# Forgetting attention in rounds of two query units, with scores a group ahead and value products a group behind

**Profiler page.** The page is one execution under the profiler, slowest core; times in us unless marked ns, Lnnn a source line. Parts: engine busy times, 40 slices in busy tenths (PEclk is TensorE's granted clock), DMA queues, the critical chain, the costliest instruction groups (busy, mean ns, idle before and its releaser), DMA issues.

```text
span 1796.7 us, 31195 instructions
## 1 busy us (share of the span) xinstructions
PE 1747.7 (97%) x12293; PEld 1681.6 (94%) x12293; DVE 1235.6 (69%) x1919; ACT 626.4 (35%) x1214; POOL 668.5 (37%) x471
## 2 busy tenths in 40 slices
PE   7999999999998999999999988999999999999997
PEld 7999999888878999989999988999999999999997
DVE  6788563676776466544465489877777777699685
ACT  4210013565651111141002335444444444434343
POOL 4554344333354567322233223555554445000000
PEclk9999999999999999999999999999999999999999
DMA  8634728675734544265536331222222221998252
GB/s 275 183 123 132 232 98 256 167 190 137 186 88 151 124 106 100 83 193 207 195 113 200 99 108 37 74 90 90 74 73 72 73 73 53 344 342 288 91 195 90
DMA packets 249314, 260.68 MB, mean 145 GB/s; under 512 B 50673, under 2 KB 202973, under 8 KB 248722
## 3 DMA queue, kind: packets, MB, share of 16 engines
q1 hardware_dynamic: 235042, 227.49, 42.4%
q10 hardware_dynamic: 14128, 31.21, 4.9%
HBM read 178.09 MB, written 76.09 MB: 141 GB/s over the span
## 4 chain that ended last, share of the span: by engine, by line
PE 56%; DVE 6%; issue 2%; DMA 2%; ACT 1%; POOL 1%; SPq 0%; POOLq 0%; ACTq 0%; DVEq 0%
PE bank L156 52%; DMA act_raw<-act_scratch 1%; PE bank L1940 1%; PE bank L1958 1%; PE bank L1960 1%; DMA gate<-gate_scratch 1%; DVE merged L2245 1%; DVE x_forms L3032 0%; DVE prod L2238 0%; PE bank L1959 0%; DVE conv L3112 0%; DVE xt L3002 0%; POOL up_forms L2596 0%; PE bank L1925 0%; DVE y L3215 0%
## 5 line engine op out<-in xcount | busy, mean ns | idle before, releaser
L156 PE MATMUL bank<-act_hi,w_hi 128*128 128x364 f32 (+1 forms) x1296 | 438.4, 338 | 2.8 <-PEq L86 1.5
L156 PE MATMUL bank<-act_lo,w_hi 128*128 128x364 f32 (+1 forms) x1296 | 426.3, 329 | 0.0
L156 PE MATMUL bank<-act_hi,w_lo 128*128 128x364 f32 (+1 forms) x1296 | 425.7, 329 | 0.0
L156 PE MATMUL bank<-x_forms,up_forms 128*128 128x272 f32 x1848 | 258.3, 289 | 3.6 <-DVE part_v L3080 2.0
L156 PEld LDWEIGHTS bank<-act_hi,w_hi 128*128 128x128 f32 x1296 | 244.1, 188 | 16.3 <-issue 10.4
L156 PEld LDWEIGHTS bank<-x_forms,up_forms 128*128 128x128 f32 x1848 | 242.2, 188 | 4.7 <-DVE up_forms L3064 2.3
L156 PEld LDWEIGHTS bank<-act_lo,w_hi 128*128 128x128 f32 x1296 | 244.2, 188 | 0.6
L156 PEld LDWEIGHTS bank<-act_hi,w_lo 128*128 128x128 f32 x1296 | 243.8, 188 | 0.0
L156 PE MATMUL bank<-act_form,down_form 128*128 128x272 f32 x1848 | 233.4, 288 | 3.5 <-DVE y_t L3188 1.8
L156 PEld LDWEIGHTS bank<-act_form,down_form 128*128 128x128 f32 x1848 | 231.7, 188 | 4.4 <-DVE y_t L3188 2.3
L2596 POOL TENSOR_TENSOR up_forms<-up_w_raw,up_forms 128x512 fp32r<-128x512 f32 x60 | 88.1, 1469 | 190.8 <-ACT up_forms L2811 190.8
(11 more groups left out here) (350 smaller groups left out, 2985.6 us busy)
## 6 DMA issues: line engine op xcount, KB each, us to landing
down_raw<-in_w_down SPq DMA_DIRECT2D x121, 256.0 KB, 4.5
w_raw<-in_w_in SPq DMA_DIRECT2D x44, 512.0 KB, 5.1
up_w_raw<-in_w_up SPq DMA_DIRECT2D x44, 512.0 KB, 4.6
gate<-gate_scratch ACTq DMA_DIRECT2D x24, 544.0 KB, 3.7
act_scratch<-ffn_act SPq DMA_DIRECT2D x22, 544.0 KB, 4.9
act_raw<-act_scratch SPq DMA_DIRECT2D x44, 272.0 KB, 5.3
gate_scratch<-gate_out ACTq DMA_DIRECT2D x48, 182.0 KB, 2.7
w_raw<-in_w_out SPq DMA_DIRECT2D x14, 512.0 KB, 4.1
```

What stands on the lines that cost most here:

```text
L156: mm = pe.matmul(out, w(k), x(k)[:, c0:c0 + cn], start=first and k == ks[0] and n == 0, stop=last and k == ks[-1] and n == 2, skip_group_c ...
```

**Old kernel.**

| what | value |
|---|---|
| time, median of 3 runs | 1803.05 us (1801.84 to 1804.47) |
| profiled execution | 1798.54 us, span 1796.7 us |
| PE busy over the span | 1747.7 us (97%) |
| DVE busy | 1235.6 us (69%) |
| ACT busy | 626.4 us (35%) |
| POOL busy | 668.5 us (37%) |
| attention: first scores to last turning | 297.5 to 547 us |

**Computes.**

```python
def attend(blk):                       # fox_attention
    qb, cqb, pb = blk
    s = jnp.einsum('bqhd,bkhd->bhqk', qb, k).astype(jnp.float32) * scale
    s = s + jnp.transpose(cqb, (0, 2, 1))[..., None] - c_kT[:, :, None, :]
    s = jnp.where((k_pos[None, :] <= pb[:, None])[None, None], s, NEG_INF)
    p = jax.nn.softmax(s, axis=-1)
    return jnp.einsum('bhqk,bkhd->bqhd', p.astype(v.dtype), v)
...
gates = jax.nn.sigmoid(z[..., COL_GATE:].reshape(bn, L, N_BRANCH, D_MODEL))
```

**Modification.** The loops of all five engines run over 40 groups (four pairs and the sampled unit in each head) in place of 72 units. In round c TensorE does the first unit's scores of group c+1, a gate half, the second unit's scores, in some rounds a second gate half, the turnings of both units of group c, and the value product of group c-1. Rounds of a head hold 1, 1, 1, 2 and 2 halves. VectorE scales probabilities a round before they are turned, and the probabilities have four buffers in place of three. The work of each unit and of each gate piece stays as it was.

```diff
-        prob = sb("prob", [P, 3, TP])
+        prob = sb("prob", [P, 4, TP])
...
+        N_GROUPS, LAST = 5 * HEADS, 3 * GATES - 1
+        members = [[UNITS * h + 2 * i, UNITS * h + 2 * i + 1][:2 if i < 4 else 1] for h in range(HEADS) for i in range(5)]
+        parts_at = {c: [] for c in range(N_GROUPS + 1)}
+        parts_at[0].append((2, None))
+        todo = [(3 + k // 2, k % 2) for k in range(7 * HEADS)]
+        for c in range(N_GROUPS):
+            for _ in range((1, 1, 1, 2, 2)[c % 5]):
+                parts_at[c].append(todo.pop(0))
+        assert not todo
+        parts_at[N_GROUPS].append((LAST - 1, None))
+        ended = {c: [p for p, part in parts if part != 0] for c, parts in parts_at.items()}
+        free_at = {c: p // 3 + 2 for c, ps in ended.items() for p in ps if p % 3 == 2 and p // 3 + 2 <= GATES}
...
 # gpsimd
+            for c in range(-1, N_GROUPS + 1):
+                if c == 0:
+                    add_mask(members[1][0])
+                if 0 <= c < N_GROUPS - 1:
+                    if len(members[c + 1]) > 1:
+                        add_mask(members[c + 1][1])
+                    if c + 2 < N_GROUPS:
+                        add_mask(members[c + 2][0])
+                if c + 1 in free_at:
+                    scale(free_at[c + 1])
+                if c in free_at:
+                    high(free_at[c])
+                if c - 1 in free_at:
+                    low(free_at[c - 1])
...
 # tensor
-            for n in range(N + 2):
-                if n in group_of:
-                    pv(group_of[n])
-                if n in half_of:
-                    gate_piece(*half_of[n])
-                elif n in piece_of:
-                    gate_piece(piece_of[n])
-                if n + 2 < N:
-                    score(n + 2)
-                if n < N:
-                    turn(n)
+            for c in range(N_GROUPS + 1):
+                ahead = members[c + 1] if c + 1 < N_GROUPS else []
+                parts = parts_at[c]
+                if ahead:
+                    score(ahead[0])
+                for part in parts[:1]:
+                    gate_piece(*part)
+                if len(ahead) > 1:
+                    score(ahead[1])
+                for part in parts[1:]:
+                    gate_piece(*part)
+                if c < N_GROUPS:
+                    for n in members[c]:
+                        turn(n)
+                if c:
+                    pv(c - 1)
+            gate_piece(LAST)
...
 # scalar: exp(0), exp(1) ahead of the loop
+            for c in range(N_GROUPS + 2):
+                ahead = members[c + 1] if c + 1 < N_GROUPS else []
+                if c >= 2:
...
+                    out_part(c - 2)
+                for n in ahead[:1]:
+                    exp(n)
+                if c >= 2:
+                    out_high(c - 2)
+                for n in ahead[1:]:
+                    exp(n)
+                for p in ended.get(c, (LAST,)):
+                    gate(p)
+                    gate_store(p)
+                if c < N_GROUPS:
+                    for n in members[c]:
+                        prob_out(n)
...
 # vector
-                if n >= 3:
-                    dve.wait_ge(turn_done, n - 2)
+                if n >= 4:
+                    dve.wait_ge(turn_done, n - 3)
...
-            for n in range(N + 2):
-                if n < N:
-                    normalise(n)
-                if n in group_of:
-                    out_sum(group_of[n])
-                if n in piece_of and n < N:
-                    gate_scale(piece_of[n])
...
-                if n + 2 < N:
-                    row_max(n + 2)
+            normalise(0)
+            normalise(1)
+            for c in range(N_GROUPS + 2):
+                ahead = members[c + 1] if c + 1 < N_GROUPS else []
+                for n in ahead[:1]:
+                    row_max(n)
+                if c >= 2:
+                    out_sum(c - 2)
+                for n in ahead[1:]:
+                    row_max(n)
+                for n in ahead[:1]:
+                    normalise(n)
+                for p in ended.get(c, (LAST,)):
+                    gate_scale(p)
+                for n in ahead[1:]:
+                    normalise(n)
+                if c >= 2:
+                    out_low(c - 2)
```

More of the change, by code:

```diff
@@ L421, in attention_engines @@
         GATES, N = GATES_ATT, HEADS * UNITS
-        prob = sb("prob", [P, 3, TP])
+        prob = sb("prob", [P, 4, TP])
         vals = sb("vals", [P, 2, 11, HD])
-        sb("gap_vals", [P, 2 * 11 * HD])
+        sb("gap_vals", [P, 2 * 11 * HD - TP])
         o_part, o_sum = sb("o_part", [HD, 256]), sb("o_sum", [HD, 2, 256])
@@ L434, in attention_engines @@
         mask = sb("mask", [P, P])
-        row = sb("row_stats", [P, 3, 3])
+        row = sb("row_stats", [P, 3, 4])
         ntop, total, inv = (row[:, n] for n in range(3))
@@ L531, in load_values @@
             sp.dma_start(vals[:, j, 9:11], cached).then_inc(v_ld[j], 16)
-        free_at = {n: p // 3 + 2 for n, p in piece_of.items() if p % 3 == 2 and p // 3 + 2 <= GATES}
         def sync(sp):
@@ L553, in sync @@
             load_gate(3)
-            for n in range(N + 3):
-                h, i = divmod(n + 2, UNITS)
+            for c in range(N_GROUPS + 2):
+                h, i = divmod(c + 1, 5)
                 if i == 0 and 1 <= h <= HEADS - 1:
@@ L563, in sync @@
                         sp.dma_start(m.tab[0][:], m.tab_d[:, 0:NB]).then_inc(m.tab_ld[0], 16)
-                if n - 1 in group_of:
-                    out_store(group_of[n - 1])
-                h, i = divmod(n - 2, UNITS)
+                if c >= 2:
+                    out_store(c - 2)
+                h, i = divmod(c - 1, 5)
                 if i == 0 and 1 <= h < HEADS - 1:
@@ L569, in sync @@
                     load_values(sp, h + 1)
-                if n - 2 in free_at:
-                    load_gate(free_at[n - 2] + 2)
+                if c - 1 in free_at:
+                    load_gate(free_at[c - 1] + 2)
         def gpsimd(pool):
@@ L615, in gpsimd @@
             split_tile(pool, m, ws, 1, 1, by_channel(m.gain1[:]))
[L616 to L620, removed]
-                if n + 2 < N:
[L622 to L627, removed]
+            for c in range(-1, N_GROUPS + 1):
[10 more added lines that the diff above has]
+                    high(free_at[c])
+                if c - 1 in free_at:
+                    low(free_at[c - 1])
+                step = c - (N_GROUPS - 5)
                 if 0 <= step < 6:
@@ L668, in turn @@
                 for k, (c, cn, _) in enumerate(key_blocks(unit(n))):
-                    mm = pe.transpose(pp[0:cn, n % 2, k * P:k * P + nq], prob[0:nq, n % 3, c:c + cn], m.ident[0:nq, 0:nq])
+                    mm = pe.transpose(pp[0:cn, n % 2, k * P:k * P + nq], prob[0:nq, n % 4, c:c + cn], m.ident[0:nq, 0:nq])
                 mm.then_inc(turn_done, 1)
@@ L722, in exp @@
                 nq, _, nk, _ = extent(n)
-                x = n % 3
+                x = n % 4
                 act.wait_ge(top_done, n + 1)
@@ L771, in scalar @@
             gate_store(1)
+            exp(1)
             act.wait_ge(entry.y_st, 128)
-            for n in range(N + 2):
-                if 1 <= n <= N:
-                    prob_out(n - 1)
-                if n in group_of:
-                    if group_of[n] == 0:
+            for c in range(N_GROUPS + 2):
+                ahead = members[c + 1] if c + 1 < N_GROUPS else []
+                if c >= 2:
+                    if c == 2:
                         for a in range(2):
                             act.wait_ge(entry.up_st[a], 32)
[L780 to L787, removed]
+                    out_part(c - 2)
[11 more added lines that the diff above has]
+                        prob_out(n)
         def vector(dve):
```

**After the run.** The kernel now needs 0.94% more time.

The kernel takes 1819.62 us (median of 4 runs, 1817.79 to 1820.66) beside 1802.44 us for the kernel before: 17.2 us slower, ratio 1.0094 with a 95% interval of 1.0077 to 1.0112. The profiled execution took 1820.66 us, with a span of 1818.9 us (1796.7 before).

What follows compares the result with a forecast made beforehand. The prediction took TensorE to bound the attention stage. Its terms, 11 + 4 + 3 + 1 + 4 - 7.4 = +15.6 us, less some 4 us, led to a forecast of 1814 us, range 1801 to 1822.

Steps and rivals of the forecast that it cites:

- The four long waits at head ends: In even heads, a gate half waits some 2.8 us for the finished piece's read-out, four times: 11 us slower.
- The short waits with the sampled unit ahead: Same turn in rounds with the sampled unit ahead: read-out and its latency, 0.7 us, four times: 3 us slower.
- Scalings slowed beside GpSimd in these waits: VectorE's scalings run longer while GpSimd prepares gate weights in these rounds: perhaps 1 us each, 4 us slower.
- The start: Round 0's first scores wait for the row maximum of unit 1: about 1 us slower.
- The clock: Idle stretches of this length may lower TensorE's clock, about 1 us each on average: 4 us slower.
- The removed waits: Turnings stop waiting for VectorE's scaling (5.7 us), and the clock loss behind the longest goes (1.7 us): 7.4 us gained.
- The 4 us taken off for spared changes between kinds of matmul and for overlaps: Some 4 us deducted from the summed slowdown for fewer switches between kinds of matmul and for overlooked overlaps.

**Why the prediction was right in its direction and size, and which terms missed.**

The change made the kernel 17.2 us slower (1802.44 to 1819.62 us), where 1814 us had been forecast, slower, within 1801 to 1822 us.

**The main cause: TensorE waited 16.6 us at the one gate bank, in nine rounds that hold the end of one gate piece and the start of the next.** The lower clock behind some of these waits added to it. The change reads the finished piece out of PSUM only after the row maximum of the next group's second unit and the scaling of its first. With that read-out moved ahead of the two, and nothing else, the kernel took 1802.63 us, level with before (ratio 1.0010, 1.0000 to 1.0019); with four more such rounds it took 1836.13 us.

**The four long waits at head ends: right.** 2.8 us each had been added up from durations of before (row maximum of 896 keys, reciprocal, scaling of 1024, read-out); they measured 2.90, 2.82, 2.82 and 2.90 us.

**The short waits with the sampled unit ahead: right.** Forecast 0.7 us each, measured 0.63, 0.72, 0.63 and 0.63 us.

**Scalings slowed beside GpSimd in these waits, 4 us in the sum: wrong, 0 us.** That much had been added because a scaling in the kernel before had taken 2.48 us beside GpSimd. The scaling inside the wait ran in 0.97 to 0.98 us each time, which the 2.8 us of the chain already held. GpSimd's timeline in the kernel after, at the end of head 2, shows why:

```profile
405.35 0.45 POOL L582 TENSOR_TENSOR nck<-nck,mask 128x128 f32<-128x128 f32 x1 [2.12 <-DVE row_stats L814]
405.76 2.82 POOL L598 TENSOR_TENSOR w_lo<-w_raw,w_hi 128x1024 fp32r<-128x1024 f32 x1
```

GpSimd first adds a mask that waits for the same row maximum, and begins its long operation at 405.76 us, when the scaling (from 405.38 us) is under way. So the scaling met only the mask addition, and ended 0.56 us behind it. The next scaling, behind the read-out, met the long operation and took 2.16 us for 896 keys, where one at 440.73 us, with no GpSimd instruction under way, took 0.69 us; but nothing waited for that one in the change. The Trainium skill, "GPSIMD Engine Reference", section "Specifications", says that GpSimd shares its SBUF interfaces with VectorE, with contention for VectorE's instructions in a 2-port mode or with two SBUF inputs; the trace agrees that the two contend, in the 2.16 against 0.69 us. In the kernel whose rounds never mix two pieces such scalings (1.93 to 2.42 us) did come onto the path, and are part of why it stayed at 1806.41 us.

**The start, about 1 us: too small.** The first scores waited 1.30 us for a row maximum, near the forecast, and the next round's 0.91 us; but round 0 itself mixes two pieces, with a wait of 2.52 us that the forecast left out.

**The clock, 4 us: about right in the sum.** In the stage the granted clock fell behind the start and behind two of the four long waits, 5.1 us in all. Behind the other two, of the same length, it stayed at 1.00; what decides between them no run here shows. With the read-out moved it was 1.00 throughout the stage. At the lower level matmuls of 364 columns started 0.30 us apart, against 0.17 us. The Trainium skill, "TensorE: Matmul & The Clock Gate", section "What's actually happening", names two levels, 1.2 and 2.4 GHz; the trace agrees roughly, as the two spacings stand at 1.8 to 1 and the levels at 2 to 1.

**The removed waits, 7.4 us: right in kind, paid back elsewhere.** No turning waits for a scaling any more, and the dip behind the longest such wait is gone: 5.2 + 1.7 us, and the old 0.5 us wait of scores. New waits of scores for row maxima (2.7 us, of which 2.2 us are those of the start above) and of one value product for a sum (1.1 us) took back about half; with the read-out moved, all remaining waits were 7.0 us (3.3 + 2.6 + 1.1), beside 5.7 us before, which fits that kernel being level with before and not faster.

**The 4 us taken off for spared changes between kinds of matmul and for overlaps: the step that failed.** No row had priced them. The plain sum was +15.6 us, and the terms as measured add up to 11.4 + 2.6 + 4.7 + 5.1 + 1.7 - 7.4 = +18.1 us (long waits, short waits, start, clock, waits not foreseen, waits removed). With the read-out moved, waits are 1.3 us above those of before (7.0 against 5.7) and the clock loss 1.7 us below, -0.4 us in all; from the first scores to the first matmul behind the stage that kernel needs 265.6 us, the kernel before 264.8 us. So nothing is left that spared changes could have brought. Without the deduction the forecast would have been 1818 to 1819 us, its errors of 4 us (GpSimd) and 3.7 us (the start, 1.30 + 0.91 + 2.52 against 1) cancelling, which would have been luck.

What stays open: from the first scores to the first matmul behind the stage, the kernel after needs 283.9 us in its trace and the kernel before 264.8 us, 19.1 us more, while waits and clock explain 18.1 us. The waits count only idle time after the modelled end of a matmul, so some of it may lie in restarting; that wasn't measured alone. Behind the stage, the trace of the kernel after has one more dip of the clock (0.89 and 0.77 over 717 to 737 us, 3.4 us). It follows a wait of 1.50 us that stands in the trace of before too, without a dip there, so it is not shown to belong to the change.

**What to carry to other kernels.**

Where two pieces of work go through one buffer, put its read-out ahead of all work for later units on the engine that reads, and go through the rounds one by one for those that hold an end and a start: the pattern may come only every second head. Filler work between a producer and its consumer only fills if its own buffer is free. If a new schedule brings no gain after its stall is mended, add up the waits that are left: here 7.0 us of other waits stood in place of 5.7 us of old ones, on an engine that was busy for 97% of the span.

**What the runs showed of the hardware that I had not expected.**

In the attention stage of all five traces, a scaling of 896 or 1024 keys that began while a GpSimd instruction was under way ended a fixed time behind that instruction's end: 0.54 to 0.56 us for 1024 keys (40 scalings) and 0.47 to 0.49 us for 896 keys (31 scalings). It made no difference whether GpSimd was adding a mask for 0.45 us, casting for 1.50 us or subtracting for 2.82 us. So the 0.98 us of a scaling of 1024 keys already contains some 0.4 us spent beside a mask addition, and none of these traces shows that scaling undisturbed. A GpSimd operation that began while a scaling was under way did not hold it up. Read-outs of a gate piece, which take one of their two inputs from PSUM, kept their 0.52 to 0.54 us whatever GpSimd did.

Behind idle stretches of TensorE of 2.8 to 2.9 us its clock fell in two cases of four in one trace, at 1.7 us each; when a second wait of 2.4 us followed 9 to 11 us behind, as in the kernel with more mixed rounds, the clock dipped at three of the four places.
